# Row squares in a buffer of their own, more staging and state buffers, and reordered loads in a hybrid decoder layer on eight cores

**Profiler page.** The page is one execution under the profiler, slowest core; times in us unless marked ns, Lnnn a source line. Parts: engine busy times, 40 slices in busy tenths (PEclk is TensorE's granted clock), DMA queues, the critical chain, the costliest instruction groups (busy, mean ns, idle before and its releaser), DMA issues.

```text
span 837.5 us, 12184 instructions; the slowest of 8 cores (826.8 to 837.5 us)
## 1 busy us (share of the span) xinstructions
PE 691.8 (83%) x4417; PEld 406.2 (49%) x4417; DVE 290.8 (35%) x508; ACT 215.4 (26%) x443; POOL 219.4 (26%) x287
## 2 busy tenths in 40 slices
PE   0684629989999997799976788786999699999994
PEld 0342324546666566466643455453655355444442
DVE  0576424475100201344340232342242346343433
ACT  3264223253112211111121323213942011111010
POOL 7253121312000303355525263333322010000000
PEclk9997856989999999899996899896999799999998
DMA  9953230098460598958867369889904931252522
GB/s 208 257 184 114 100 101 1 11 168 123 91 87 1 72 157 127 169 134 169 161 130 93 40 74 124 112 119 124 170 12 128 175 55 70 100 196 106 201 101 101
DMA packets 81468, 97.76 MB, mean 117 GB/s; under 512 B 4593, under 2 KB 75778, under 8 KB 76546
## 3 DMA queue, kind: packets, MB, share of 16 engines
q0 software_dynamic: 60272, 44.11, 40.0%
q1 hardware_dynamic: 21138, 52.87, 19.3%
HBM read 125.18 MB, written 15.89 MB: 168 GB/s over the span
## 4 chain that ended last, share of the span: by engine, by line
PE 64%; DMA 19%; ACT 5%; issue 4%; POOL 3%; DVE 3%; SPq 0%; DVEq 0%; ACTq 0%; POOLq 0%
PE P L307 25%; PE P L683 15%; PE P L313 10%; DMA ss<-S0f 5%; DMA W<-w_in 5%; DMA cv<-cv 3%; PE P L406 3%; DMA bias_s<-biasS 2%; PE T L324 2%; PE P L335 1%; PE P L344 1%; POOL Sb L1379 1%; PE P L431 1%; ACT xsb L709 1%; POOL xsb L1263 1%
## 5 line engine op out<-in xcount | busy, mean ns | idle before, releaser
L307 PE MATMUL P<-hT,W 128*128 128x384 bf16 x1536 | 271.5, 336 | 0.7 <-DVE branchT L1137 0.7
L307 PEld LDWEIGHTS P<-hT,W 128*128 128x128 bf16 x1536 | 154.2, 101 | 103.7 <-issue 15.4
L683 PE MATMUL P<-wo,branchT 128*128 128x512 bf16 x576 | 124.6, 379 | 0.0
L313 PE MATMUL P<-W,hT 128*128 128x384 bf16 x576 | 96.3, 329 | 0.0
L683 PEld LDWEIGHTS P<-wo,branchT 128*128 128x128 bf16 x576 | 56.3, 98 | 67.5
L313 PEld LDWEIGHTS P<-W,hT 128*128 128x128 bf16 x576 | 56.5, 99 | 37.1 <-issue 1.2
L753 ACT ACTIVATE branchT<-P 128x384 bf16<-128x384 f32 x48 | 23.0, 490 | 116.1 <-PE P L307 116.0
L1223 DVE TENSOR_TENSOR ysl<-P,xres 128x512 f32<-128x512 f32 x36 | 24.9, 692 | 76.2 <-PE P L683 76.2
L917 ACT ACTIVATE xres<-ysl 128x2048 f32<-128x2048 f32 x9 | 17.2, 1910 | 107.1 <-DVE ysl L1223 107.1
L1252 POOL TENSOR_SCALAR nms<-nss 128x1 f32<-128x1 f32 x19 | 4.0, 213 | 141.8 <-ACT xsb L709 68.9
L324 PE MATMUL T<-ident,xsb 128*128 128x128 bf16 x144 | 12.8, 259 | 30.0 <-POOL xsb L1263 30.0
(11 more groups left out here) (178 smaller groups left out, 866.2 us busy)
## 6 DMA issues: line engine op xcount, KB each, us to landing
W<-w_in POOLq DMA_DIRECT2D x14, 1536.0 KB, 17.8
xf<-xpre SPq DMA_DIRECT2D x8, 1024.0 KB, 10.7
xf<-xp SPq DMA_DIRECT2D x8, 1024.0 KB, 6.0
wo<-w_out POOLq DMA_DIRECT2D x4, 2048.0 KB, 30.7
xres<-xp SPq DMA_DIRECT2D x8, 1024.0 KB, 5.0
yp<-ysl SPq DMA_DIRECT2D x8, 1024.0 KB, 4.2
S0f<-s SPq DMA_DIRECT2D x16, 288.0 KB, 4.7
ss<-S0f SPq DMA_DIRECT2D x16, 288.0 KB, 3.9
```

Source lines behind the costliest of these rows:

```text
L307: ins = pe.matmul(P[b][0:m, 0:n], lhsT=w[:, k, c0:c0 + m], rhs=act_T[:, k, t0:t0 + n], start=(k == 0), stop=(k == 15))
L313: ins = pe.matmul(P[b][:, 0:n], lhsT=act_T[:, k, t0:t0 + 128], rhs=w[:, k, c0:c0 + n], start=(k == 0), stop=(k == 15))
L683: ins = pe.matmul(P[b][:, 0:512], lhsT=branchT[:, k, t * 128:(t + 1) * 128], rhs=wo[q][:, k, :], start=(k == 0), stop=(k == 15))
```

**Timings so far.**

| | us |
|---|---|
| time, median of 3 runs | 841.22 |
| the profiled execution's own time | 838.52 |
| span of its slowest core | 837.5 |
| spans of its eight cores | 826.8 to 837.5 |
| TensorE matmul busy | 691.8 (83%) |
| VectorE busy | 290.8 (35%) |
| ScalarE busy | 215.4 (26%) |
| GpSimd busy | 219.4 (26%) |

**Reference program.**

```python
h = rmsnorm(x, norm_w)
a_u, a_v, a_g, b_q, b_k, b_v, b_r, b_g, x_q, x_g = split(h @ w_in)
# A: spatial gating over chunks of 128 positions
a_vn = rmsnorm(a_v, a_vnorm_w)
a_o = a_u * (tril(w_s) @ a_vn + b_s)
# B: gated linear attention with a recurrent state per head
log_a = log_sigmoid(b_r @ b_wa + b_ba) / 16
S_t = exp(log_a_t) * S_{t-1} + k_t^T v_t;  o_t = q_t S_t
o_b = rmsnorm(o, b_onorm_w)
# X: attention into 256 memory keys and values (cached ones for the samples)
mk, mv = split(rmsnorm(mem, mem_norm_w) @ w_mem_kv)
o_x = softmax(x_q mk^T / sqrt(128)) mv
y = x + concat(a_o * silu(a_g), o_b * silu(b_g), o_x * silu(x_g)) @ w_out
return rmsnorm(y, final_norm_w), mk, mv, final states, a_vn of the samples
```

**Change tried.** The squares of the row norms go to a buffer `junk` instead of the buffer that the scaled rows fill later; GpSimd takes over the wait for the transposes. The row tiles, the gates of the own rows and the transposes are put in another order on all engines; row tile 4 and those behind it are asked for only when the first weight slab has landed. Memory keys and values get eight staging buffers instead of two, the sample states five instead of four. The first three cached keys are asked for ahead of the wait for the state stores. The first residual rows are asked for behind the biases instead of ahead of them. The last output tile is squared, scaled and stored by quarters of 512 columns, with the scaling shared by VectorE and ScalarE.

```diff
 # buffers
+        junk = sb("junk", [128, D], BF16)
...
+        S0f.append(sb("S0f4", [128, 3, 192], F32))
...
-        kst = [sb(f"kst{i}", [128, 256], F32) for i in range(2)]
+        kst = [sb(f"kst{i}", [128, 256], F32) for i in range(8)]
...
 # TensorE
             decay("p", 0)
-            rows_tr(4)
             z("p", 0)
...
                 keys("p", 0, c, wk)
-                rows_tr(5 + c)
+                rows_tr(4 + c)
+            rows_tr(7)
             banks(0, 1, 2)
             decay("p", 1)
-            rows_tr(8)
             z("p", 1)
-            rows_tr(9)
-            rows_tr(10)
             for c in range(3):
                 keys("p", 1, c, wk)
+            rows_tr(8)
             banks(3, 4, 5, 0, 1, 2)
-            rows_tr(11)
             for c in range(3):
+                rows_tr(9 + c)
                 free(f"T{c % 2}")
...
-                rows_tr(12 + c)
-            decay("m", 0)
-            z("m", 0)
...
-                if k in (5, 11):
-                    rows_tr(15 + k // 6)
-
-            for b in (1, 2):
+                if k % 3 == 2:
+                    rows_tr(12 + k // 3)
+
+            for b in range(3):
                 decay("m", b)
                 z("m", b)
...
 # ScalarE
-                    if i >= 10:
-                        act.wait_ge(S["xtr"], at("xtr", i - 2, 1))
-                    out, src = (x_tok[:, i, :] if i < 8 else xsb[i % 2][:]), xf[i % 3]
+                    if i:
+                        act.wait_ge(S["ss"], at("ss", i - 1))
+                    out, src = junk[:], xf[i % 3]
...
-            for i in range(5):
+            for i in range(4):
                 square(i)
             r_copy("p", 0)
-            square(5)
             softplus("p", 0)
-            for i in range(6, 10):
+            for i in range(4, 8):
                 square(i)
             r_copy("p", 1)
             softplus("p", 1)
-            square(10)
-            square(11)
             for b in range(2):
                 for c in range(3):
                     prefix_decay(b, c)
+            for i in range(8, 11):
+                square(i)
             for c in range(3):
+                square(11 + c)
                 kob_prefix(c)
-                square(12 + c)
-            r_copy("m", 0)
-            softplus("m", 0)
-            square(15)
             for k in range(0, 16, 2):
                 m_scale(k)
-                if k == 6:
-                    square(16)
-            for b in (1, 2):
+                if k in (2, 6, 10):
+                    square(14 + (k - 2) // 4)
+            for b in range(3):
                 r_copy("m", b)
                 softplus("m", b)
...
-                if j >= 2:
-                    act.wait_ge(S[f"kvo{j % 2}"], at(f"kvo{j % 2}", j - 2))
-                else:
+                if j == 0:
                     act.wait_ge(S["xsb"], at("xsb", 18))
-                act.copy(out=kst[j % 2][:], in_=P[...][:, 0:256])
+                act.copy(out=kst[j][:], in_=P[...][:, 0:256])
...
-            for t in range(9):
+            for t in range(8):
                 act.wait_ge(S["y"], at("y", t, 3))
                 act.activation(out=xres[t % 2][:], in_=ysl[t % 2][:], func=AF.Square, accum_out=yss[:, t:t + 1])
+            for q in range(4):
+                act.wait_ge(S["y"], at("y", 8, q))
+                act.activation(out=xres[0][:, q * 512:(q + 1) * 512], in_=ysl[0][:, q * 512:(q + 1) * 512], func=AF.Square,
+                               accum_out=yss[:, 8 + q:9 + q])
+            act.wait_ge(S["yrs"], at("yrs", 8))
+            act.wait_ge(S["yn"], at("yn", "w", 3))
+            for q in (1, 3):
+                act.activation(out=ysl[0][:, q * 512:(q + 1) * 512], in_=ysl[0][:, q * 512:(q + 1) * 512], func=AF.Copy,
+                               scale=yrs[:, 8:9])
...
 # GpSimd
+                if 10 <= i < 17:
+                    pool.wait_ge(S["xtr"], at("xtr", i - 2, 1))
...
-            cast_state(0)
-            for j in range(4):
-                pool.wait_ge(S[f"so{j}"], last(f"so{j}"))
             pool.wait_ge(S["o_tr"], at("o_tr", 8))
             for s in range(3):
                 load_key(s)
+            cast_state(0)
+            for j in range(5):
+                pool.wait_ge(S[f"so{j}"], last(f"so{j}"))
             for s in range(2):
                 load_value(s)
             pool.memset(Qx[:], 0.0)
...
 # SyncE
+                if i == 4:
+                    sp.wait_ge(S["w0"], at("w0", "k"))
                 sp.dma_start(out=xf[i % 3][:], in_=src[t * 128:(t + 1) * 128, :])
...
-                if s >= 4:
-                    sp.wait_ge(S[f"so{s % 4}"], at(f"so{s % 4}", s - 4))
+                if s >= 5:
+                    sp.wait_ge(S[f"so{s % 5}"], at(f"so{s % 5}", s - 5))
...
             sp.wait_ge(S["gu"], at("gu", 5, 2))
-            for t in range(2):
-                src = dr["xp"][t * 128:(t + 1) * 128, :]
-                sp.dma_start(out=xres[t][:], in_=src)
             sp.wait_ge(S["xp_pv"], at("xp_pv", 1, 3))
             sp.dma_start(out=wv_b[:], in_=dr["a_vnorm_w"].partition_broadcast(128))
             sp.dma_start(out=biasT[:], in_=dr["biasT"])
             sp.dma_start(out=biasS[:], in_=dr["biasS"])
+            for t in range(2):
+                src = dr["xp"][t * 128:(t + 1) * 128, :]
+                sp.dma_start(out=xres[t][:], in_=src)
```

More of the change, by code:

```diff
@@ L150, in program @@
         vss = sb("vss", [128, 9, 2], F32); vsum = sb("vsum", [128, 16], F32); vms = sb("vms", [128, 16], F32); vrs = sb("vrs", [128, 16], F32)
-        yss = sb("yss", [128, 16], F32); yms = sb("yms", [128, 16], F32); yrs = sb("yrs", [128, 16], F32)
+        yss = sb("yss", [128, 12], F32); yms = sb("yms", [128, 16], F32); yrs = sb("yrs", [128, 16], F32)
         amx = sb("amx", [128, 12, 4], F32); anb = sb("anb", [128, 12, 4], F32); asm = sb("asm", [128, 12, 4], F32); ars = sb("ars", [128, 12, 4], F32)
@@ L219, in program @@
         S0f = [sb(f"S0f{i}", [128, 3, 192], F32) for i in range(4)]
+        assert place["at"] <= G0 - 8192
+        area(L3)
+        S0f.append(sb("S0f4", [128, 3, 192], F32))
         area(BR0)
@@ L243, in program @@
         area(G0 - 8192)
-        kst = [sb(f"kst{i}", [128, 256], F32) for i in range(2)]
+        kst = [sb(f"kst{i}", [128, 256], F32) for i in range(8)]
+        assert place["at"] == G0
         area(K0)
@@ L300, in slab @@
             def slab(name):
-                pe.wait_ge(S["w_" + name], at("w_" + name))
-                return W[SLABS[name][3]]
+                slot = SLABS[name][3]
+                pe.wait_ge(S[f"w{slot}"], at(f"w{slot}", name))
+                return W[slot]
             def feat(b, m, act_T, t0, n, w, c0, name, *key):
@@ L824, in act_program @@
                 act.wait_ge(S["kv_mm"], at("kv_mm", *what))
-                if j >= 2:
-                    act.wait_ge(S[f"kvo{j % 2}"], at(f"kvo{j % 2}", j - 2))
-                else:
+                if j == 0:
                     act.wait_ge(S["xsb"], at("xsb", 18))
-                act.copy(out=kst[j % 2][:], in_=P[bank_of[("kvk", j) if j < 4 else ("kvv", (j - 4) // 2, j % 2)]][:, 0:256]).then_inc(S["kst"], up("kst", j))
+                act.copy(out=kst[j][:], in_=P[bank_of[("kvk", j) if j < 4 else ("kvv", (j - 4) // 2, j % 2)]][:, 0:256]).then_inc(S["kst"], up("kst", j))
             def key_rows(ci, tb):
@@ L842, in o_squares @@
                     act.wait_ge(S["o_tr"], at("o_tr", ci - 1))
+                elif ci == 0:
+                    act.wait_ge(S["so4"], last("so4"))
                 for h in range(4):
@@ L913, in act_program @@
                 act.copy(out=vnb[0][:, half * 384:(half + 1) * 384], in_=vnf[:, half * 384:(half + 1) * 384]).then_inc(S["vnc"], up("vnc", half))
-            for t in range(9):
+            for t in range(8):
                 act.wait_ge(S["y"], at("y", t, 3))
                 act.activation(out=xres[t % 2][:], in_=ysl[t % 2][:], func=AF.Square, accum_out=yss[:, t:t + 1]).then_inc(S["yss"], up("yss", t))
+            for q in range(4):
+                act.wait_ge(S["y"], at("y", 8, q))
+                act.activation(out=xres[0][:, q * 512:(q + 1) * 512], in_=ysl[0][:, q * 512:(q + 1) * 512], func=AF.Square,
+                               accum_out=yss[:, 8 + q:9 + q]).then_inc(S["yss"], up("yss", 8, q))
+            act.wait_ge(S["yrs"], at("yrs", 8))
+            act.wait_ge(S["yn"], at("yn", "w", 3))
+            for q in (1, 3):
+                act.activation(out=ysl[0][:, q * 512:(q + 1) * 512], in_=ysl[0][:, q * 512:(q + 1) * 512], func=AF.Copy,
+                               scale=yrs[:, 8:9]).then_inc(S["yss"], up("yss", 9, q))
         def dve_program(dve):
@@ L984, in dve_program @@
             dve.tensor_tensor(out=WTs[:], in0=wss_f[:], in1=maskT[:].unsqueeze(1).broadcast_to([128, 4, 128]), op=ALU.mult).then_inc(S["WT"], up("WT", 1))
-            for i in range(5):
+            for i in range(4):
                 features(i)
```

(75 more changed lines are left out.)

**Forecast.** TensorE was taken to set the pace wherever data reach it, with the change cutting its standstills. The terms summed to 45 us, from 841.2 to 796; 798 us was taken because freed waits often meet hidden transfers, range 784 to 816.

**After the run.** Change in run time: -3.9%.

The changed kernel takes 809.3 us at the median, against 840.4 us for the kernel before in the same comparison; the ratio is 0.9613 (95% interval 0.9566 to 0.966), about 32 us less. The forecast was 798 us, with a range of 784 to 816.

What follows compares the result with a forecast made beforehand.

Steps and rivals of the forecast that it cites:

- the head: Stretch 84.8 to 126.8 us: an own buffer for squares ends their wait for tile i-2's transposes; about 20 us gained.
- the masked scores: TensorE's 11.1 us wait for masked scores hangs on two staging buffers; nearly all goes, 9 us gained.
- the state stage: Stage of the sample states: the fifth state buffer finds an engine that hardly waits there; about 1 us gained.
- the first cached keys: TensorE's 10.7 us wait for them halves, as the queries' zeroing still stands behind the last state store; 5 us.
- the biases with the stage behind them: TensorE's 8.8 us wait for normalised v rows goes, as bias loads now precede 2 MB of residual rows; 8 us.
- the tail: The 10.50 us behind the last matmul: square and scale run by quarters on two engines; about 2.5 us gained.
- rows 4 to 7: Row tiles queued behind the first weight slab, which should land earlier alone; even to a few us of gain.

**Why the forecast held, and where its sum failed.**

The time lay in the range and the direction was right, but the forecast's sum was 45 us and about 32 came. By stage, on the mean of the cores, the head gave 13.5 us (forecast 20), the masked scores 8.5 (9), the state stage -2.0 (1), the first cached keys 1.5 (5), the biases with the stage behind them 9.2 (8) and the tail 1.7 (2.5). The masked scores, the biases and the tail came as forecast and for the reason given. The largest term, the head, came for another reason than the one given: the change also moved squares on ScalarE, the forecast did not count that move, and it is this that paid. So it is in part luck that the time lay in the range.

**The main cause: the order in which work stands in two in-order queues, ScalarE's program and SyncE's list of transfers, more than the number of buffers.** Moving three row squares ahead of three copies on ScalarE, in the kernel before and with nothing else, took the time from 843.57 to 826.36 us (17 us, ratio 0.9798), as much as over half of the whole gain. It brought the keys of the own half 17.0 us forward, where the whole change brought them 13.5 us: on balance the other edits of the head cost more than they gave. Putting the biases behind the residual rows again cost the changed kernel 9.8 us. The eight staging buffers are the one addition of buffers among those tried that shows in the times; with two of them again the changed kernel was 6.7 us slower. The changed kernel with its squares behind the copies again was not run.

**The head: the right stretch, the wrong cause.** The forecast said that tile i's square waits for the transposes of tile i-2 because it writes into their buffer, so that an own buffer frees it. With that wait put back, the changed kernel took 809.99 us, the same as without it (809.3) within the noise. What set the pace of 10 us stands in ScalarE's timeline of the kernel before, core 5 (start us, us, engine and line, operation, output and input, idle before and what ended it):

```profile
99.19 1.01 ACT L744 COPY kob_p<-T 128x1024 bf16<-128x1024 bf16 x1 [7.95 <-PE T L395]
100.10 1.91 ACT L709 ACTIVATE xsb<-xf 128x2048 bf16<-128x2048 f32 x1
...
110.37 1.01 ACT L744 COPY kob_p<-T 128x1024 bf16<-128x1024 bf16 x1 [8.27 <-PE T L395]
111.28 1.91 ACT L709 ACTIVATE xsb<-xf 128x2048 bf16<-128x2048 f32 x1
```

Each square starts right behind a copy of the transposed keys, and no wait of its own stands before it. The copy at 110.37 us had idled 8.27 us for transposes on TensorE; those stand in TensorE's program behind row tile 12, and that tile waited for its own square, the one at 100.10. So each tile went once around through ScalarE, GpSimd, TensorE and back, only because the square stood behind the copy. The Trainium skill says in "TensorE: Matmul & The Clock Gate", in the section "Architectural detail: the array is 16× 32×32, not 1× 128×128", that ScalarE's queue is strict FIFO; the trace agrees, with the square of tile 12 starting at 100.10 behind the copy here, and at 92.66, with no wait for its rows, on the slowest core of the kernel with the three squares moved.

**What the head gave back.** The forecast counted rows 4 to 7 "as even to a few us of gain". In fact the second decay of the earlier half, which needs tile 7, starts 6.3 us later (69.4 us instead of 63.1 on the mean of the cores). The cause is again an order: ScalarE's program now has the squares of tiles 4 and 5, too, behind the softplus of the first gates, where those of tiles 6 and 7 already stood. ScalarE's timeline of the changed kernel, core 3, shows it:

```profile
26.09 1.91 ACT L710 ACTIVATE junk<-xf 128x2048 bf16<-128x2048 f32 x1 [8.42 <-DMA xf<-xpre]
...
40.83 0.57 ACT L721 COPY rT<-P 16x512 f32<-16x512 f32 x1 [12.74 <-PE P L341]
...
48.47 0.63 ACT L733 ACTIVATE gtl<-gte 128x512 f32<-128x512 f32 x1
49.01 1.89 ACT L710 ACTIVATE junk<-xf 128x2048 bf16<-128x2048 f32 x1
...
61.77 1.91 ACT L710 ACTIVATE junk<-xf 128x2048 bf16<-128x2048 f32 x1 [6.59 <-DMA xf<-xpre]
```

Tile 3 is squared at 26.09 us, tile 4 at 49.01 behind the softplus. Tile 7, which takes tile 4's buffer, can then only be asked for at 54.3 us and is squared at 61.77. That row tile 4 is held back until the first weight slab has landed looks like the cause, and is not: without the hold the slab landed 39.7 us behind its issue instead of 29.6, the tile was squared no earlier (48.2 us on the mean of the cores instead of 47.2), and the kernel took 810.87 us, the same within the noise. With the hold gone and the squares of tiles 4 and 5 moved forward as before, 3.6 of the 6.3 us came back, and the keys of the own half began 4.6 us earlier. The other 2.7 us stay open; one thing left different is that TensorE's program has four row tiles behind the first keys of the earlier half instead of three.

**The masked scores: right, and partly returned.** The forecast said that TensorE's wait of 11.1 us for the masked scores hangs on the two staging buffers, and took 9; the gap shrank by 8.5 us, and came back in full with two staging buffers again. But the stage of the sample states behind it, forecast to gain 1 us by the fifth state buffer, took 2.0 us more (88.1 us on the mean of the cores), and with two staging buffers again it took 2.4 us less. VectorE's waits in this stage, on the slowest core of the changed kernel, show what it met (us in total, times, longest us):

```profile
DVE S0b L1074 <- DMA S0f<-s: 34.5, 11, 9.0
```

On the slowest core of the kernel before the same wait for state loads was 24.1 us. On the mean of the cores it was 26.0 us in the changed kernel, 16.5 in the kernel before, and 1.0 in the changed kernel with two staging buffers again. The stage starts earlier against the same weight slabs, which follow on the memory projection, and its loads and stores queue with them: the DMA share of the stage is 0.86, and was 0.77. That the eight staging buffers bring the loss is shown: the three kernels with two of them took 85.7 to 86.5 us for this stage on the mean of the cores, the five with eight 87.4 to 90.0. That the transfers are the mechanism is read from the waits; whether the earlier start or the stores of memory keys and values, which are no longer waited for, does it was not tried apart. The fifth state buffer was not tried by itself either: with it and two staging buffers the stage was 0.5 us shorter than in the kernel before.

**The first cached keys: too large.** The forecast halved TensorE's wait of 10.7 us for them, since the zeroing of the queries still stands behind the last state store; 1.5 us came. That zeroing is the tighter limit. On six of the eight cores of the kernel before, and on three of the changed kernel, the first cached scores wait last for the spread queries (`Qx`) and not for the keys. GpSimd zeroes and fills them when the last state store has landed; in the changed kernel, core 3 (start us, us, engine and line, operation, output and input, idle before and what ended it):

```profile
424.69 1.48 POOL L1405 DMA_DIRECT2D cv<-cv  x2 [1.70 <-DMA ss<-S0f]
426.16 1.94 POOL L1425 MEMSET Qx<- 128x2176 bf16 x1
428.23 0.65 POOL L1412 COPY Qx<-qxT 128x32 bf16<-128x32 bf16 x4
```

The queries are ready at 428.88 us and the scores start at 430.27, so faster keys could have won about 1 us more here (an estimate from these rows). In the kernel before, the three requests for the keys, 2.35 us of GpSimd's time, stood between the store and this work; with them moved ahead, little more than that could be won, by the same estimate. The keys themselves landed more slowly. In the changed kernel the keys are asked for at 418.53 us, 5.2 us behind the start of the last state update (413.34) instead of 11.5 (440.07 and 428.57 in the kernel before), but they took 11.61 us to land instead of 6.84:

```profile
413.34 1.07 DVE S0f L1087 x3
...
418.53 11.61 DMA ck<-ckT
430.27 1.01 PE P L560 x4
```

This is the chain of the changed kernel (start us, us, what). A weight slab of 1,536 KB is asked for at 412.29 us, 6.2 us ahead of the keys, where before the keys followed theirs by 12.5 us; the last state stores run beside them too. No run took this apart.

**The biases: right.** The forecast said that 2 MB of residual rows ahead of the biases caused TensorE's wait of 8.8 us for the normalised v rows, and took 8. The wait is gone in the changed kernel and came back as 9.7 us when the rows were put ahead again, with the last bias landing 17.1 us behind its issue; in the changed kernel it is 7.8 us (output and input, queue, count, KB each, us from issue to landing):

```profile
xres<-xp SPq DMA_DIRECT2D x2, 1024.0 KB, 13.9
...
bias_s<-biasS SPq DMA_DIRECT2D x1, 384.0 KB, 7.8
```

The Trainium skill says in "DMA: Bandwidth & Descriptors", section "Queues, rings and completion order", that on each DMA engine descriptors of a ring are consumed in order; 17.1 us behind the rows and 7.8 ahead of them agree with that.

**The tail: right, a little large.** The quarters took the end behind the last matmul from 11.0 to 9.3 us on the mean of the cores, 1.7 us for a forecast of 2.5. On the slowest core's chain the square fell from 2.01 to 0.73 us and the scale from 2.35 to 1.34, but the last of the additions that join the quarters' sums puts 0.71 us on GpSimd there.

**What to carry to other kernels.**

When an engine's instruction starts without a wait of its own, look at what stands ahead of it in the same program: a ready square behind a copy that waits for another engine cost 17 us here, and the buffer link that the code suggested cost nothing that the times show. Before a reorder counts as a gain, follow every instruction that it moves back: the same change put two other squares behind a softplus, a later stage started 6.3 us later, and moving them forward again won back 3.6 of these. And where a gap closes, ask which transfers the next stage will then meet; of the 8.5 us closed here, the state stage gave back about 2.

**What the runs showed of the hardware that was not expected.**

A wait of TensorE can cost more than its length. In the changed kernel 16 matmuls of 128x512 take 3.45 us when TensorE has been busy, but 5.09 us behind a wait of 6.60 us. First a row of TensorE's timeline with that wait, then two of the chain (start us, us, what):

```profile
54.52 1.87 PE L330 MATMUL T<-ident,x_tok 128*128 128x128 bf16 x16 [6.60 <-POOL x_tok L1278]
```

```profile
56.39 5.09 PE P L313 x16
...
62.37 3.45 PE P L313 x16
```

The stretches (from and to, length, then busy us of PE, PEld, DVE, ACT and POOL, granted clock, DMA share, GB/s) tell why; the wait is in the first, the slow matmuls begin in the second:

```profile
48.00:54.50 6.50, 0.00 (x0) 0.01 (x1) 3.23 (x4) 6.17 (x7) 2.95 (x4) 0.86 0.00 1
...
56.40:58.50 2.10, 2.10 (x6) 0.73 (x5) 1.59 (x2) 0.00 (x0) 1.72 (x3) 0.50 0.90 316
...
62.40:65.80 3.40, 3.40 (x19) 1.61 (x18) 2.35 (x2) 1.37 (x2) 1.55 (x3) 1.00 0.84 333
```

The granted clock behind the wait is 0.50, the lower of its two levels (1.2 GHz), and 1.00 (2.4 GHz) a few us later. These 1.6 us were in no term of the forecast.

The order of two large groups of transfers at the start of this kernel, the first weight slab and row tile 4 with those behind it, could be turned around for nothing: the slab landed 29.6 or 39.7 us behind its issue at the same time of the whole, 809.3 and 810.87 us.
